# First projections reordered: transposes of the next block among the projections, normalization and emptying of PSUM on ACT, latents first, loads ahead

## The edit

The first projections are written anew on every engine. PE makes the transposes of the next block between the projections of this one, and projects the latents and the rope keys before `u`. ACT scales the tiles (three `hb` buffers), takes mean and epsilon into its square root, and empties all four `u` banks and stores them; DVE keeps the small reciprocals, `hT`, and the norm of the latents. There are four buffers for `x`. The loads of the first four tiles and of this stage's weights are issued in setup; to make room, setup's scratch tiles lie in `ATB`, and `krT`, `tm1` and `tm2` in the unused rows of `rope`. Two POOL jobs stay as they were: the copies to `wsc` and the tables. In the diff some lines are left out, mostly removed ones that stand in the listing above.

```diff
@@ -82,20 +82,21 @@
 
 
 def setup_tiles(T, sb, es0, es):
-    T["pos_i"] = sb(es, "pos_i", [128, 1024], I32)
-    T["ang"] = sb(es, "ang", [128, 1024], F32)
-    T["t1"] = sb(es, "t1", [128, 1024], F32)
-    T["ki"] = sb(es, "ki", [128, 1024], I32)
+    at = T["ATB"][:].rearrange("p m i q -> p (m i q)")
+    T["pos_i"] = at[:, 0:2048].bitcast(I32)
+    T["ang"] = at[:, 2048:4096].bitcast(F32)
+    T["t1"] = at[:, 4096:6144].bitcast(F32)
+    T["ki"] = at[:, 6144:8192].bitcast(I32)
+    T["gmem"] = at[:, 8192:10240].bitcast(F32)
+    T["memn"] = at[:, 10240:12288].rearrange("p (t d) -> p t d", t=2)
+    T["memnT"] = at[:, 12288:14336].rearrange("p (k c) -> p k c", k=8)
+    T["junk"] = at[:, 14336:16384].rearrange("p (t d) -> p t d", t=2)
     T["memt"] = T["ckvnT"][:].bitcast(F32).rearrange("p (t d) -> p t d", t=2)
...
     sp.dma_start(out=T["patf"][:], in_=H["cpat"]).then_inc(S["ld_pat"], 16)
+    for ti in range(4):
+        sp.dma_start(out=T["xts"][ti][:], in_=token_rows(H["x"], ti)).then_inc(S["ld_x%d" % ti], 16)
...
     pool.dma_start(out=T["wkv"], in_=H["mem_w_kv"].rearrange("(k p) c -> p k c", p=128)).then_inc(S["ld_wkv"], 16)
+    wa, w = T["wa"], H["w_in"].rearrange("(k p) c -> p k c", p=128)
+    for c0, o, n in ((512, O_CQ, 256), (768, O_CKV, 128), (896, O_CKV, 64), (960, O_KR, 32), (992, O_CKV, 64), (1056, O_KR + 16, 16), (1072, O_KR, 16), (0, O_U, 512)):
+        pool.dma_start(out=wa[:, :, c0:c0 + n], in_=w[:, :, o:o + n]).then_inc(S["ld_wa"], 16)
...
     c.on(dve.memset(T["ones_b"][:], 1.0))
+    c.on(dve.memset(T["epsc"][:], EPS))
...
@@ -400,24 +407,20 @@
 
 
 def a_tiles(T, sb, es):
-    T["wa"] = sb(es, "wa", [128, 8, NA], BF16)
     T["gq"] = sb(es, "gq", [128, 2], F32)
     T["gkv"] = sb(es, "gkv", [128, 1], F32)
     T["uc"] = sb(es, "uc", [128, 4, 512], BF16)
-    T["xts"] = [sb(es, "xt%d" % i, [128, D], F32) for i in range(2)]
     T["junkb"] = sb(es, "junkb", [128, D], BF16)
-    T["hbs"] = [sb(es, "hb%d" % i, [128, D], BF16) for i in range(2)]
-    T["ssx"] = sb(es, "ssx", [128, 3, 4], F32)
+    T["hbs"] = [sb(es, "hb%d" % i, [128, D], BF16) for i in range(3)]
+    T["ssx"] = sb(es, "ssx", [128, 4, 3], F32)
     T["hTs"] = [sb(es, "hT%d" % i, [128, 8, 512], BF16) for i in range(2)]
     T["sq"] = sb(es, "sq", [128, 3, 512], BF16)
-    for n in ("rq", "rkv", "tm1", "tm2"):
+    for n in ("rq", "rkv"):
         T[n] = sb(es, n, [128, 512], F32)
 
 
 def a_pool(pool, H, T, S):
-    wa, w = T["wa"], H["w_in"].rearrange("(k p) c -> p k c", p=128)
-    for c0, o, n in ((0, O_U, 512), (512, O_CQ, 256), (768, O_CKV, 128), (896, O_CKV, 64), (960, O_KR, 32), (992, O_CKV, 64), (1056, O_KR + 16, 16), (1072, O_KR, 16)):
-        pool.dma_start(out=wa[:, :, c0:c0 + n], in_=w[:, :, o:o + n]).then_inc(S["ld_wa"], 16)
+    w = H["w_in"].rearrange("(k p) c -> p k c", p=128)
     wqv = H["w_q_up"].rearrange("(k p) (h c) -> p k h c", p=128, c=96)
     for k in range(2):
         for c0, c1, o in ((0, 96, 0), (96, 112, 80), (112, 128, 64)):
...
@@ -467,135 +470,166 @@
     sp.dma_start(out=T["gq"][:], in_=col_view(H["q_norm"]), allow_slow_non_contiguous=True).then_inc(S["ld_g"], 16)
     sp.dma_start(out=T["gkv"][:], in_=col_view(H["kv_norm"]), allow_slow_non_contiguous=True).then_inc(S["ld_g"], 16)
 
...
+    def keep_h(c):
         sp.wait_ge(S["a_hT"], 4 * c + 4)
         sp.dma_start(out=H["hsc"][c], in_=T["hTs"][c % 2][:]).then_inc(S["st_h%d" % (c % 2)], 16)
...
+
+    for ti in range(4, NT):
+        sp.wait_ge(S["a_hb"], ti - 3)
+        sp.dma_start(out=T["xts"][ti % 4][:], in_=token_rows(H["x"], ti)).then_inc(S["ld_x%d" % (ti % 4)], 16)
+        if ti % 4 == 0 and ti >= 8:
+            keep_h(ti // 4 - 2)
+    keep_h(NQ - 2)
+    keep_h(NQ - 1)
     for i in range(2):
+        sp.wait_ge(S["st_u%d" % i], 16 * (NQ // 2))
         sp.wait_ge(S["st_h%d" % i], 16 * (NQ // 2))
 
 
...
+def a_act(act, H, T, S):
+    PS, sq, eps = T["PS"], T["sq"], T["epsc"]
+
+    def spread(ti):
+
+        if ti < NT:
+            sx = T["ssx"][:, ti % 4, :]
+            act.wait_ge(S["ld_x%d" % (ti % 4)], 16 * (ti // 4 + 1))
+            if ti > 0:
+                act.wait_ge(S["a_sq"], ti)
+            if ti >= 4:
+                act.wait_ge(S["a_hb"], ti - 3)
+            act.activation(out=T["junkb"][:], in_=T["xts"][ti % 4][:], func=AF.Square, accum_out=sx[:, 0:1]).then_inc(S["a_sq"], 1)
+            act.wait_ge(S["a_sq"], ti + 1)
+            act.activation(out=sx[:, 1:2], in_=sx[:, 0:1], func=AF.Sqrt, scale=1.0 / D, bias=eps[:, 0:1]).then_inc(S["a_std"], 1)
+
+    def normed(ti):
+        if ti < NT:
+            act.wait_ge(S["a_rstd"], ti + 1)
+            if ti >= 3:
+                act.wait_ge(S["a_tr"], ti - 2)
+            act.activation(out=T["hbs"][ti % 3][:], in_=T["xts"][ti % 4][:], func=AF.Copy, scale=T["ssx"][:, ti % 4, 2:3]).then_inc(S["a_hb"], 1)
+
+    def lat_square(c, m):
+        act.wait_ge(S["a_pj"], 9 * c + m + 1)
+        if c > 0:
+            act.wait_ge(S["a_ss"], 2 * c - (m < 2))
+        act.activation(out=sq[:, m, :], in_=PS[4 + m][:, :], func=AF.Square).then_inc(S["a_lsq"], 1)
+
+    def lat_root(c, m):
+        act.wait_ge(S["a_ss"], 2 * c + m + 1)
+        if c > 0:
+            act.wait_ge(S["a_lat"], 3 * c - 1 + m)
+        act.activation(out=(T["rq"], T["rkv"])[m][:], in_=PS[2 + m][:, :], func=AF.Sqrt, scale=(1.0 / 256, 1.0 / 128)[m], bias=eps[:, 0:1]).then_inc(S["a_lstd"], 1)
+
+    def u_copy(c, m):
+        act.wait_ge(S["a_pj"], 9 * c + 5 + m + 1)
+        if c >= 1:
+            act.wait_ge(S["st_u%d" % ((c - 1) % 2)], 16 * ((c - 1) // 2 + 1))
+        act.copy(out=T["uc"][:, m, :], in_=PS[m][:, :]).then_inc(S["a_u"], 1)
+
+    spread(0)
+    spread(1)
+    for ti in range(5):
+        normed(ti)
+        spread(ti + 2)
     for c in range(NQ):
...
+        k = 4 * (c + 1) + 1
+        lat_square(c, 0)
+        lat_square(c, 1)
+        normed(k)
+        lat_square(c, 2)
+        spread(k + 2)
+        lat_root(c, 0)
+        lat_root(c, 1)
+        normed(k + 1)
+        u_copy(c, 0)
+        spread(k + 3)
+        u_copy(c, 1)
+        normed(k + 2)
+        u_copy(c, 2)
+        spread(k + 4)
+        u_copy(c, 3)
+        act.wait_ge(S["a_u"], 4 * c + 4)
+        act.dma_start(out=H["usc"].rearrange("(m p) n -> p m n", p=128)[:, :, c * 512:(c + 1) * 512], in_=T["uc"][:]).then_inc(S["st_u%d" % (c % 2)], 16)
+        normed(k + 3)
+        spread(k + 5)
 
 
 def a_dve(dve, T, S):
     PS = T["PS"]
     rq, rkv, tm1, tm2 = T["rq"], T["rkv"], T["tm1"], T["tm2"]
     r = slice(64, 96)
...
+
+    def rstd(ti):
+        if ti < NT:
+            sx = T["ssx"][:, ti % 4, :]
+            dve.wait_ge(S["a_std"], ti + 1)
+            if ti >= 4:
+                dve.wait_ge(S["a_hb"], ti - 3)
+            dve.reciprocal(out=sx[:, 2:3], in_=sx[:, 1:2]).then_inc(S["a_rstd"], 1)
+
+    def columns(ti):
+        if ti < NT:
+            c, i = divmod(ti, 4)
+            dve.wait_ge(S["a_tr"], ti + 1)
+            if i == 0 and c >= 2:
+                dve.wait_ge(S["a_pj"], 9 * (c - 1))
+                dve.wait_ge(S["st_h%d" % (c % 2)], 16 * (c // 2))
+            dve.tensor_tensor(out=T["hTs"][c % 2][:, :, i * 128:(i + 1) * 128], in0=T["PSB"].rearrange("p (k c) -> p k c", k=8), in1=T["gpre"][:].unsqueeze(2).to_broadcast([128, 8, 128]), op=ALU.mult).then_inc(S["a_hT"], 1)
+
+    rstd(0)
+    rstd(1)
+    for ti in range(4):
+        rstd(ti + 2)
+        columns(ti)
+    rstd(6)
     for c in range(NQ):
+        k = 4 * (c + 1)
         cs = slice(c * 512, (c + 1) * 512)
...
+        columns(k)
+        rstd(k + 3)
+        dve.wait_ge(S["a_pj"], 9 * c + 4)
+        dve.tensor_tensor(out=tm1[:, :], in0=PS[0][r, :], in1=T["rope"][64:96, cs], op=ALU.mult).then_inc(S["a_rot"], 1)
+        columns(k + 1)
+        dve.wait_ge(S["a_pj"], 9 * c + 5)
+        dve.tensor_tensor(out=tm2[:, :], in0=PS[1][r, :], in1=T["rope"][96:128, cs], op=ALU.mult).then_inc(S["a_rot"], 1)
+        dve.wait_ge(S["a_rot"], 2 * c + 2)
+        dve.tensor_tensor(out=T["krT"][:, cs], in0=tm1[:, :], in1=tm2[:, :], op=ALU.add).then_inc(S["a_kr"], 1)
         dve.wait_ge(S["a_lstd"], 2 * c + 1)
         dve.reciprocal(out=rq[:], in_=rq[:]).then_inc(S["a_lrs"], 1)
...
+        rstd(k + 4)
+        dve.wait_ge(S["a_lrs"], 2 * c + 1)
         if c == 0:
             dve.wait_ge(S["ld_g"], 32)
         for m in range(2):
...
+            dve.scalar_tensor_tensor(out=T["cqnT"][:, m, cs], in0=PS[4 + m][:, :], scalar=T["gq"][:, m:m + 1], in1=rq[:], op0=ALU.mult, op1=ALU.mult).then_inc(S["a_lat"], 1)
+        columns(k + 2)
+        dve.wait_ge(S["a_lstd"], 2 * c + 2)
+        dve.reciprocal(out=rkv[:], in_=rkv[:]).then_inc(S["a_lrs"], 1)
+        rstd(k + 5)
+        dve.wait_ge(S["a_lrs"], 2 * c + 2)
+        dve.scalar_tensor_tensor(out=T["ckvnT"][:, cs], in0=PS[6][:, :], scalar=T["gkv"][:, 0:1], in1=rkv[:], op0=ALU.mult, op1=ALU.mult).then_inc(S["a_lat"], 1)
+        columns(k + 3)
+        rstd(k + 6)
 
 
 def a_pe(pe, T, S):
```

(123 more changed lines are left out.)

## The program it belongs to

```python
h = rms_norm(x, pre_norm)                       # x: [8, 4096, 1024]
proj = einsum('bld,dc->blc', h, w_in)           # w_in: [1024, 6048]
u_ssm, z_ssm, c_q, c_kv, k_rope, z_mla, q_mem, z_mem, gate_logits = split_columns(proj)
# widths  512    512  256   128      32    512    512    512         3072
y_ssm = s5_branch(u_ssm, ...)                   # scan in both directions, gelu, gated
q = rms_norm(c_q, q_norm) @ w_q_up              # 8 heads of 64 + 32
kv = rms_norm(c_kv, kv_norm) @ w_kv_up          # 8 heads of 64 + 64
k_rope = apply_rope(k_rope, cos, sin)           # [t1*cos - t2*sin, t2*cos + t1*sin]
y_mla = softmax attention over 4096 keys, 8 heads
y_mem = memory_branch(q_mem, mem, ...)          # 256 keys, 4 heads
merged = sum of sigmoid(gate_i) * ((silu(z_i) * y_i) @ w_branch_i)
out = x + rms_norm(merged @ w_out, post_norm)
```

## Baseline

| what | value |
|---|---|
| time, median of 3 runs | 2551.33 us (2548.37 to 2551.51) |
| the profiled execution, its own time | 2550.43 us |
| its span, slowest core | 2548.9 us (cores 2530.4 to 2548.9) |
| busy over the span: PE / DVE / ACT / POOL | 80% / 45% / 58% / 24% |
| busy tenths of PE, first 10 of 40 slices of 64 us | 0 3 2 4 3 3 4 5 5 9 |
| of DVE | 4 6 3 4 7 7 6 5 5 3 |
| of ACT | 1 0 1 2 1 1 1 2 0 9 |
| of POOL | 0 0 4 2 9 9 9 0 0 0 |
| granted TensorE clock | 9 6 5 7 6 6 6 7 6 9 |

### Its profile

How to read it: one execution, slowest core, us unless ns; L and a number is a source line. 1 busy time by engine, 2 the same in 40 slices (tenths; PEclk the granted TensorE clock), 3 DMA queues, 4 the chain that set the end, 5 groups by cost and what they waited for, 6 DMA issues and landing times. The chain is left out here.

```text
span 2548.9 us, 49264 instructions; the slowest of 8 cores (2530.4 to 2548.9 us)
## 1 busy us (share of the span) xinstructions
PE 2049.1 (80%) x17408; PEld 1117.0 (44%) x17408; DVE 1141.3 (45%) x1731; ACT 1470.6 (58%) x1805; POOL 618.7 (24%) x410
## 2 busy tenths in 40 slices
PE   0324334559999999999999999788599999999997
PEld 0212112225555555555555555466244444444443
DVE  4634776553333333333343333276445445544532
ACT  1012111209999999999999999777334333433321
POOL 0042999000000000000000000187033333333332
PEclk9657666769999999999999999999799999999998
DMA  7099233233333345633343433251844654564443
GB/s 128 1 134 128 76 98 99 83 69 77 76 75 85 65 92 113 134 82 98 86 107 90 106 81 83 73 170 39 260 132 117 153 141 111 150 153 132 113 96 70
DMA packets 312172, 266.01 MB, mean 104 GB/s; under 512 B 207952, under 2 KB 239440, under 8 KB 307152
## 3 DMA queue, kind: packets, MB, share of 16 engines
q1 hardware_dynamic: 224832, 199.68, 28.6%
q0 software_dynamic: 64528, 59.15, 15.2%
q10 hardware_dynamic: 22576, 4.03, 0.9%
HBM read 229.17 MB, written 95.40 MB: 127 GB/s over the span
## 5 line engine op out<-in xcount | busy, mean ns | idle before, releaser
L889 ACT ACTIVATE PTp<-psa 128x1024 bf16<-128x1024 f32 x1024 | 1014.3, 1022 | 53.9 <-PE psa L832 5.3
L832 PE MATMUL psa<-QT,KT 96*128 96x512 bf16 x2048 | 611.7, 380 | 34.5 <-ACT PTp L889 21.4
L843 PEld LDWEIGHTS psa<-VA,PTp 128*128 128x128 bf16 x8192 | 385.4, 97 | 247.9 <-issue 4.0
L843 PE MATMUL psa<-VA,PTp 128*128 128x65 bf16 x8192 | 416.6, 193 | 1.9 <-issue 1.3
L1485 PE MATMUL psa<-c_hT,wg 128*128 128x512 bf16 x1536 | 364.6, 381 | 8.9 <-DMA wg<-wsc 8.4
L809 PE MATMUL psa<-zh,wzz 128*128 128x512 bf16 x1024 | 305.8, 380 | 0.0
L1312 ACT ACTIVATE gth<-psa,bgh 128x512 f32<-128x512 f32 x192 | 131.9, 687 | 299.3 <-PE psa L1485 299.3
L938 DVE CAST zo<-psa 128x512 bf16<-128x512 f32 x128 | 88.6, 692 | 422.0 <-PE psa L809 422.0
L832 PEld LDWEIGHTS psa<-QT,KT 96*128 96x128 bf16 x2048 | 161.1, 97 | 205.7 <-issue 99.0
L1485 PEld LDWEIGHTS psa<-c_hT,wg 128*128 128x128 bf16 x1536 | 149.2, 98 | 190.4 <-issue 16.3
L592 PE MATMUL psa<-ident_b,hb 128*128 128x128 bf16 x256 | 29.6, 287 | 234.1 <-DVE hT L540 169.9
(11 more groups left out here) (220 smaller groups left out, 2454.7 us busy)
## 6 DMA issues: line engine op xcount, KB each, us to landing
wg<-wsc SPq DMA_DIRECT2D x192, 256.0 KB, 2.6
wzz<-wsc SPq DMA_DIRECT2D x64, 512.0 KB, 4.3
xt<-x SPq DMA_DIRECT2D x32, 512.0 KB, 5.6
zsc<-zo SPq DMA_DIRECT2D x64, 256.0 KB, 2.8
out<-x POOLq DMA_DIRECT2D x32, 512.0 KB, 4.1
out<-ot POOLq DMA_DIRECT2D x32, 512.0 KB, 6.5
zT<-zsc SPq DMA_DIRECT2D x24, 512.0 KB, 8.4
wsc<-w_in POOLq DMA_DIRECT2D x40, 256.0 KB, 4.9
```

The costliest lines, as they stand in the source:

```text
L832: o = pe.matmul(PS[2 * (n % 2) + i][:, :], lhsT=T["KT"][h % 2][0:96, kt * 128:(kt + 1) * 128], rhs=T["QT"][qi % 2][0:96, :], start=True, s ...
L843: o = pe.matmul(PS[4 + qi % 2][:, q * 65:(q + 1) * 65], lhsT=T["PTp"][n % 3][:, i * 512 + q * 128:i * 512 + (q + 1) * 128], rhs=T["VA"][h ...
L889: act.activation(out=T["PTp"][n % 3][:], in_=T["PSP"][n % 2][:, :], func=AF.Exp, scale=scale).then_inc(S["m_p"], 1)
```

## Forecast, written ahead of the run

The prediction took DVE and PE alternating, 48 us a block, as the bound, then POOL's tables: 439 us plus 8 of setup delay, 447 against 552, saves 105 us. It forecast 2446 us, range 2420 to 2480.

## Measured

New time over old: 0.9691, so faster.

The changed kernel takes 2470.85 us (median of 4 runs, 2468.87 to 2471.78), the kernel before beside it 2549.85 us: a ratio of 0.9691 (95% interval 0.9674 to 0.9708), 79 us less. The profiled execution has a span of 2470.2 us. Some executions of a program on all eight cores fall into a slower state, with one die at a lower clock; the times and ratios here are those of the other executions.

The account below looks back on a forecast made before the run.

Parts of the forecast that it names:

- What bounds the stage before: First projections, until about 550 us: DVE and PE alternate on each block of 512 tokens, 48 us a block.
- What the reordering gives: First projections: 28 us a block expected; eight blocks and a 12 us first fill end PE at about 376 us.
- That POOL would set the new end: End of the first projections' stage: POOL's tables finish last, at 447 us, after PE at about 376.
- The size: Whole kernel: stage end at 447 against 552 us saves 105 us; nothing behind the barrier changes.
- The delay of setup: Setup before the barrier: early loads share the DMA engines with setup's own loads, costing 8 us.
- The copies' queue: POOL's weight copies: moving the w_in load to setup frees 20 us, faster x and hT traffic takes about 8 back.
- The end: Stage end: tables from about 225 end at 439 us, 447 with setup's delay; nothing added after the last table.
- the scaling of a tile: DVE in the first projections: the change takes away four normalizations of 2.6 us a block.
- a guess for the waits: First projections: waits between engines bring the 18 to 20 us that DVE keeps to 28 us a block.

## Review

### Why the prediction was right, and where it was off

**What bounds the stage before: right.** The prediction read the stage as DVE and PE taking turns, 48 us for a block of 512 tokens. It is 48.7 us. The waits of DVE before, from 141 to 552 us (what was waited for, us in total, times, longest), show one more part of the turn:

```profile
DVE rq L561 <- PE psa L622: 80.3, 8, 10.1
```

DVE stood 10 us in each block waiting for the sums of squares of the latents, which PE made last. The change makes these sums before `u`. The wait for them is now ACT's, 2.4 us a block, and beside other work:

```profile
ACT rq L522 <- PE psa L661: 19.5, 8, 3.3
```

**What the reordering gives: right, 28 us a block expected, 25.2 measured.** This is the main cause of the gain: PE's last projection ends at 380 us, the barrier's delay of 24 us included, where before it ended at 535 and the stage at 551. What shrank is PE's waiting. PE was busy with the stage's transposes and projections for 172 us before and 160 after (slowest core of each profile), so its own work, with the granted clock, gave 1.5 us a block. On a kernel in which POOL no longer hides it (POOL's weight copies issued between its table steps, 25.7 us a block), the scaling put back on DVE made it 30.1 us, the next block's transposes put back together 32.8, both 39.4, and the time rose from 2408.2 us to 2451.7, 2444.6 and 2496.2 us. The other 9 of the 23 us between 48.7 and 25.7 were not tried alone. The latents ahead of `u`, with DVE's 10 us wait gone, is a likely owner, argued from the rows above and not shown by a run; ACT emptying all `u` banks and the four buffers for `x` came with it and are not told apart from it.

**That POOL would set the new end: right, and it is why 79 us came and not the 170 that PE's end alone would give.** After the change PE's projections end at 380 us and POOL's tables at 460 (medians). With the sixteen copies of weights issued between the table steps, and nothing else changed, POOL ended at 394 us and the time fell by 63 us, to 2408.2 us.

**The size: 105 us forecast, 79 measured, 2446 against 2470.85 us.** The terms that were mis-sized:

- *The delay of setup by the stage's weights and first x tiles, now loaded there, was put at 8 us and was 24* (139.2 to 163.2 us at the barrier). The step that failed priced the early loads only by their sharing of the DMA engines with setup's loads. What counted was that ACT issues all its parameter loads before its first function, and that these issues took longer beside the early loads: one took 20.18 us, where the longest before was 8.5, and ACT was free at 80 us instead of 54. With the weights held back until ACT was through, the barrier opened at 145.8 us and the time was 2456.7; with the x tiles held back too, at 141.0 us and 2452.6. The Trainium skill, "DMA: Bandwidth & Descriptors", section on queues, rings and completion order, says that each DMA engine goes round among the queues that have work, a packet at a time. The trace agrees in so far as from 38 to 58 us, the time of the long issue, ACT's queue moved 0.28 MB while POOL's moved 0.43 and SyncE's 3.94; before, with POOL's queue empty, it moved 0.86 MB in the same 20 us.
- *The copies' queue.* The weights taken out of it were put at 20 us; with the first x tiles they are 25 (112.1 us from POOL's first issue to its last copy with both groups of loads back in this stage, 86.9 without). The denser x, `hT` and `u` traffic was put at 8 us. From before the change to the kernel with the loads back, both with the weights in the stage, it is 19 us more (112.1 against 93.4); that all of it is this traffic is argued. Net 6.5 us for 12, as medians of the cores.
- *The end.* The forecast stopped at POOL's last table. After it come the last store's landing and the barrier: table done at 464.3 us, attention's first instruction at 470.1 on the slowest core, 6 us. When the projections were last, this was hidden.

On the slowest core the sum closes like this. The barrier opened at 164.1 us for a forecast 147 (17 more); the last copy came 90.2 us behind it for 86 (4 more); the last table was done 209.9 us later for 214 (4 less); attention began 5.8 us after that for none (6 more). That is 470.1 us for 447, 23 of the 25 us between 2446 and 2470.85. The rest lies behind the barrier, where nothing was changed, and in rounding. So the time fell inside the forecast's range although the delay of setup was too small by a factor of three.

**A reason that was too coarse.** The prediction took the scaling of a tile at a mean of 2.6 us on DVE. That mean hides two durations, 0.75 us with POOL idle and 3.8 beside its tables, as told below. Before the change a block took about 53 us while the tables ran and 41 afterwards, and four scalings of 3 us more are 12 us. The prediction did not see that contention. Its 28 us a block did not depend on it: they were added up from what DVE keeps, about 19 us, and a guess for the waits, and that the guess came within 3 us was luck.

### What to carry to other kernels

When a reordering frees the engine that bounded a stage, the end passes to whatever else must reach the same barrier; look there for waits that were free until then. Here POOL's wait of 70 us until it could issue the last of sixteen copies was hidden before, when the tables were done 100 us ahead of the stage's end. After the reordering, issuing the copies two at a time between other work gave 63 us. A load moved into an "idle" earlier stage is only free if no engine there is issuing loads that the stage waits for. Against loading in the stage itself, the early loads gained about 2 us at the stage's end when issued at the start of the program, and some 20 us of time (2452.6 against 2472.8 us) when held until ACT had issued its own.

### What the runs showed that was not expected

**The same scaling takes 0.75 or 4 us on DVE, by what POOL does.** The scaling's line before the change, core 5, by stretch (length, DVE's busy us and instructions, granted clock, DMA share, GB/s): POOL issuing loads, POOL in its tables, POOL idle:

```profile
142.00:236.00 94.00, 7.63 (x10) 0.62 1.27 163
240.00:450.00 210.00, 60.39 (x16) 0.67 0.28 87
460.00:550.00 90.00, 4.52 (x6) 0.69 0.17 59
```

That is 0.76, 3.8 and 0.75 us each. Beside the tables each of the sixteen ends 0.55 to 0.57 us behind the end of one of POOL's operations, and the four longest (6.9 to 7.0 us) wait out two of them in a row:

```profile
317.75 3.87 POOL L454 TENSOR_TENSOR ymlaT<-P,ymlaT 128x2048 f32<-128x2048 f32 x1
321.57 3.85 POOL L455 TENSOR_TENSOR ymlaT<-P,ymlaT 128x2048 f32<-128x2048 f32 x1
...
319.10 6.89 DVE L531 TENSOR_SCALAR hb<-xt,ssx 128x1024 bf16<-128x1024 f32 x1 [0.18 <-DVE ssx L527]
```

With the scaling back on DVE beside the tables (ns, min/median/max):

```profile
L583 DVE TENSOR_SCALAR hb<-xt,ssx x32: 742/2854/10392, 163.7 to 422.3; 128x1024 bf16<-128x1024 f32 x32
```

and on ACT in the changed kernel, the tables running beside half of it:

```profile
L510 ACT ACTIVATE hb<-xt,ssx x32: 1132/1147/1152, 167.9 to 352.6; 128x1024 bf16<-128x1024 f32 x32
```

ACT is slower than a free DVE, and none of its 32 was disturbed (1.13 to 1.15 us). Over POOL's tables the move saved DVE 3.8 us a tile, not the 0.75 of the bare operation. The Trainium skill, "SBUF — State Buffer", section on who interferes with whom, says that a DVE operation in a two-port mode, which such a scaling can take, and one of GpSimd exclude each other on a shared port pair for a whole instruction, and that ACT waits on no one. The trace agrees: POOL's single operations are 3.9 to 4.6 us on average, DVE's scalings end just behind them, and ACT's are never stretched. DVE's `hT` write, which reads PSUM, stays at 1.2 us throughout.

**Fifteen copies are issued, the sixteenth waits.** In the changed kernel fifteen were issued by 186 us and the last one at 254 us, after 68.5 us. With the early loads of setup held back until ACT had issued its own, the wait was the same (68.9 us on core 4), and with two copies per table step no copy waited more than 0.4 us to be issued. What fills up, and at what number, was not looked for.
